# Hybrid attention and MLP layer: latent heads multiplied by their norm weights before the norm

### What is the reference?

```python
qb = (rms_norm(mq_a, mla_q_a_norm[l]) @ mla_w_uq[l]).reshape(B, S, MLA_HEADS, MLA_QK_DIM)
kv = (rms_norm(mkv_a, mla_kv_a_norm[l]) @ mla_w_ukv[l]).reshape(
    B, S, MLA_HEADS, MLA_NOPE_DIM + MLA_V_DIM)
k_nope, vb = kv[..., :MLA_NOPE_DIM], kv[..., MLA_NOPE_DIM:]
k_rope = jnp.broadcast_to(mk_r[:, :, None, :], (B, S, MLA_HEADS, MLA_ROPE_DIM))
kb = jnp.concatenate([k_nope, k_rope], axis=-1)
qb = rms_norm(qb, mla_q_norm[l])      # y * g, y = x * rsqrt(mean(x*x) + EPS)
kb = rms_norm(kb, mla_k_norm[l])
qb = jnp.concatenate([qb[..., :MLA_NOPE_DIM], apply_rope(qb[..., MLA_NOPE_DIM:], cos_r, sin_r)], axis=-1)
kb = jnp.concatenate([kb[..., :MLA_NOPE_DIM], apply_rope(kb[..., MLA_NOPE_DIM:], cos_r, sin_r)], axis=-1)
```

### What does the change do?

GpSimd multiplies ScalarE's copies of the latent queries and keys by the norm weights into `lh`, in three operations, and VectorE then multiplies all of `lh` by the inverse roots in one. In the body the three operations stand behind `latent_roots`; in the drain their places differ a little, and the rotations of the last two tiles stand directly behind their norms.

```diff
--- before.py
+++ after.py
@@ -572,7 +572,7 @@
     B_PE, R_PE, C_PE, D_PE = 3, 3, 2, 2
     N_ACT, N_POOL, N_DVE = 6, 3, 12
     H_ACT, H_DVE = 7, 5
-    L_ACT, L_POOL, L_DVE = 4, 3, 10
+    L_ACT, L_POOL, L_DVE = 4, 5, 8
     W_DVE, V_POOL = 6, 4
     sems = list(E["sems"])
     with ExitStack() as c:
@@ -916,12 +916,17 @@
                     st.link(pool.tensor_scalar(flat, flat, 1.0 / LD, EPS, ALU.mult, ALU.add))
                     st.link(pool.tensor_tensor(flat, flat, consts[:, 16:16 + 2 * LH], ALU.pow))
 
-                def latent_gains(t, st):
-                    wait(pool, l_dve, t.n * L_DVE + 6)
-                    st.link(pool.tensor_tensor(lh[:, :, :, :], lh[:, :, :, :],
-                                               g_lat[:, :, :].rearrange("p a (b d) -> p a b d", b=1)
-                                               .broadcast_to([P, 2, LH, LD]), ALU.mult))
-                    st.end()
+                def query_gains(t, st):
+                    wait(pool, l_act, t.n * L_ACT + 1)
+                    wait(pool, l_turned, (t.n - 1) * D_PE + 1)
+                    st.add(pool.tensor_tensor(lh[:, 0, :, :], lq[:, :, :], over_heads(g_lat[:, 0, :], LH), ALU.mult))
+
+                def key_gains(t, st):
+                    wait(pool, l_act, t.n * L_ACT + 3)
+                    wait(pool, l_turned, t.n * D_PE)
+                    wait(pool, kr_kept, t.n + 1)
+                    st.add(pool.tensor_tensor(lh[:, 1, :, 0:LN], lkv[:, :, 0:LN], over_heads(g_lat[:, 1, 0:LN], LH), ALU.mult))
+                    st.add(pool.tensor_tensor(lh[:, 1, :, LN:], over_heads(kr[:, t.b, :], LH), over_heads(g_lat[:, 1, LN:], LH), ALU.mult))
 
                 def constant_row():
                     pool.memset(R["k_lo"][LD:LD + 1, :, :].bitcast(F32), 1.0).then_inc(R["k_filled"], 1)
@@ -938,14 +943,18 @@
                     value_lows(tb)
                     l = Chain(pool, l_pool, tb.n, L_POOL)
                     latent_roots(tb, l)
+                    query_gains(tb, l)
+                    key_gains(tb, l)
+                    l.end()
                     scale_probs(tb)
-                    latent_gains(tb, l)
                     E["split_m_lo"](pool, 3)
                     value_lows(tc)
                     l = Chain(pool, l_pool, tc.n, L_POOL)
+                    query_gains(tc, l)
                     latent_roots(tc, l)
+                    key_gains(tc, l)
+                    l.end()
                     scale_probs(tc)
-                    latent_gains(tc, l)
 
                 def body(i, s):
                     t = tile_at(i, s - 1)
@@ -970,7 +979,9 @@
                         value_lows(t)
                         st = Chain(pool, l_pool, t.n, L_POOL)
                         latent_roots(t, st)
-                        latent_gains(t, st)
+                        query_gains(t, st)
+                        key_gains(t, st)
+                        st.end()
                 steps(pool, body, drain, None, lambda: O["gpsimd_means"](pool))
 
             @block.scalar
@@ -1059,7 +1070,7 @@
 
                 def take_queries(t, st):
                     wait(ac, up_made, t.n * C_PE + 1)
-                    wait(ac, l_dve, (t.n - 1) * L_DVE + 6)
+                    wait(ac, l_pool, t.n * L_POOL)
                     st.add(ac.activation(lq[:, :, :], pB[:, 0:LH * LD].rearrange("p (h d) -> p h d", d=LD), ACT.Copy))
 
                 def square_queries(t, st):
@@ -1311,8 +1322,8 @@
 
                 def rotate_latents(t):
                     l = Chain(dve, l_dve, t.n, L_DVE)
-                    l.k = 6
-                    wait(dve, l_pool, t.n * L_POOL + 3)
+                    l.k = 4
+                    l.settle()
                     wait(dve, tab_l_loaded[t.b], 16 * (t.pair + 1))
                     tab = tab_l[t.b]
                     hs = LR // 2
@@ -1361,13 +1372,9 @@
                                       ALU.subtract).then_inc(m_lo_done, 1)
 
                 def norm_latents(t, l):
-                    wait(dve, l_pool, t.n * L_POOL + 2)
-                    wait(dve, l_turned, t.n * D_PE)
-                    wait(dve, kr_kept, t.n + 1)
-                    l.add(dve.tensor_tensor(lh[:, 0, :, :], lq[:, :, :], over_width(stat_l[:, 0, :], LD), ALU.mult))
-                    l.add(dve.tensor_tensor(lh[:, 1, :, 0:LN], lkv[:, :, 0:LN], over_width(stat_l[:, 1, :], LN), ALU.mult))
-                    l.add(dve.tensor_tensor(lh[:, 1, :, LN:], over_heads(kr[:, t.b, :], LH),
-                                            over_width(stat_l[:, 1, :], LR), ALU.mult))
+                    wait(dve, l_pool, (t.n + 1) * L_POOL)
+                    heads = lh[:, :, :, :].rearrange("p a h d -> p (a h) d")
+                    l.add(dve.tensor_tensor(heads, heads, over_width(stat_l[:, :, :].rearrange("p a h -> p (a h)"), LD), ALU.mult))
 
                 def drain(ta, tb, tc):
                     n = Chain(dve, n_dve, tc.n, N_DVE)
@@ -1402,10 +1409,10 @@
                     E["add"](dve, y_bank[0], 1, 0)
                     norm_latents(tb, l)
                     E["split_m_lo"](dve, 2)
+                    rotate_latents(tb)
                     w = Chain(dve, w_dve, tc.n, W_DVE)
                     row_max(tc, w)
                     prob_low(tb)
-                    rotate_latents(tb)
                     E["add"](dve, y_bank[1], 1, 1)
                     below_max(tc, w)
                     l = Chain(dve, l_dve, tc.n, L_DVE)
@@ -1415,8 +1422,8 @@
                     latent_low(tb, 0, pC, l_hi, l_lo)
                     E["add"](dve, y_bank[1], 2, 1)
                     norm_latents(tc, l)
+                    rotate_latents(tc)
                     latent_low(tb, 1, pD, l_hi, l_lo)
-                    rotate_latents(tc)
                     prob_low(tc)
                     E["add"](dve, y_bank[0], 3, 0)
                     latent_low(tc, 0, pC, last_hi, last_lo)
```

### What does the profiler show before the change?

How to read it: one execution, slowest core, us unless ns; L and a number is a source line. 1 busy time by engine, 2 the same in 40 slices (tenths; PEclk the granted TensorE clock), 3 DMA queues, 4 the chain that set the end, 5 groups by cost and what they waited for, 6 DMA issues and landing times.

```text
span 2135.4 us, 30825 instructions
## 1 busy us (share of the span) xinstructions
PE 2093.7 (98%) x9992; PEld 1735.3 (81%) x9992; DVE 1411.2 (66%) x2095; ACT 1038.9 (49%) x1854; POOL 1102.9 (52%) x899
## 2 busy tenths in 40 slices
PE   8999999899999999989999999999999999999999
PEld 7899999777777777778888888888888888888887
DVE  6788888977666655696667896666635644354463
ACT  6666666567767767643333543333333222222221
POOL 3566666645475757586666576666346600020220
PEclk9999999999999999999999999999999999999999
DMA  6232333788585756764444744443777853244363
GB/s 243 63 110 84 96 112 114 221 256 251 180 261 171 233 175 197 266 198 152 143 162 163 258 161 153 162 162 124 238 243 258 277 176 99 99 138 148 130 222 112
DMA packets 293471, 374.20 MB, mean 175 GB/s; under 512 B 27181, under 2 KB 187149, under 8 KB 291550
## 3 DMA queue, kind: packets, MB, share of 16 engines
q1 hardware_dynamic: 293342, 372.56, 54.2%
HBM read 247.28 MB, written 125.19 MB: 174 GB/s over the span
## 4 chain that ended last, share of the span: by engine, by line
PE 56%; DVE 0%; issue 0%
PE bank L128 56%; DVE f_w_lo L1940 0%; DVE f_r L2218 0%
## 5 line engine op out<-in xcount | busy, mean ns | idle before, releaser
L128 PE MATMUL bank<-f_t_hi,f_w_hi 128*128 128x512 f32 x896 | 349.6, 390 | 8.0 <-DVE f_w_lo L1940 2.7
L128 PE MATMUL bank<-f_t_hi,f_w_lo 128*128 128x512 f32 x896 | 348.8, 389 | 0.0
L128 PE MATMUL bank<-f_t_lo,f_w_hi 128*128 128x512 f32 x896 | 348.8, 389 | 0.0
L128 PE MATMUL bank<-f_w_hi,f_a_hi 128*128 128x512 f32 x896 | 348.7, 389 | 0.0
L128 PE MATMUL bank<-f_w_lo,f_a_hi 128*128 128x512 f32 x896 | 348.7, 389 | 0.0
L128 PE MATMUL bank<-f_w_hi,f_a_lo 128*128 128x512 f32 x896 | 348.7, 389 | 0.0
L2818 POOL TENSOR_TENSOR a_p_lo<-a_prob,a_p_hi 128x512 fp32r<-128x512 f32 (+1 forms) x192 | 229.5, 1206 | 153.9 <-DVE a_p_hi L2981 57.5
L2095 POOL TENSOR_TENSOR f_r<-f_r,f_y 128x512 f32<-128x512 f32 x24 | 42.0, 1788 | 325.1 <-DMA f_r<-s_x 325.1
L2197 DVE TENSOR_TENSOR f_a_lo<-f_a_raw,f_a_hi 128x1024 fp32r<-128x1024 f32 x112 | 160.3, 1431 | 73.0 <-ACT f_a_hi L2120 72.9
L128 PEld LDWEIGHTS bank<-f_t_hi,f_w_hi 128*128 128x128 f32 x896 | 168.2, 188 | 45.9 <-issue 9.1
L128 PEld LDWEIGHTS bank<-f_w_lo,f_a_hi 128*128 128x128 f32 x896 | 168.2, 188 | 34.9
(11 more groups left out here) (362 smaller groups left out, 4823.0 us busy)
## 6 DMA issues: line engine op xcount, KB each, us to landing
f_a_raw<-s_aop SPq DMA_DIRECT2D x112, 512.0 KB, 4.4
w_raw<-in_w_ff SPq DMA_DIRECT2D x64, 512.0 KB, 5.3
s_aop<-f_a SPq DMA_DIRECT2D x128, 256.0 KB, 4.4
s_aop<-f_s SPq DMA_DIRECT2D x96, 256.0 KB, 2.2
f_w_raw<-in_w_ff SPq DMA_DIRECT2D x64, 256.0 KB, 5.8
f_t_raw<-s_hop SPq DMA_DIRECT2D x14, 1024.0 KB, 8.3
f_r<-in_w_ff SPq DMA_DIRECT2D x48, 256.0 KB, 6.2
a_vals<-s_v SPq DMA_DIRECT2D x40, 264.0 KB, 5.0
```

Of the source, the lines that this page charges most:

```text
L128: ins = pe.matmul(out, a, b, start=(first and j == 0), stop=(last and j == n - 1))
```

### How fast was the old version?

| | before |
|---|---|
| measured, median of 3 | 2137.84 us (2137.68 to 2138.09) |
| profiled execution, its own time | 2137.18 us |
| its span in the trace | 2135.4 us |
| PE busy | 2093.7 us (98%) |
| DVE busy | 1411.2 us (66%) |
| POOL busy | 1102.9 us (52%) |
| ACT busy | 1038.9 us (49%) |
| 200 to 300 us: PE, DVE, POOL busy | 100.00, 87.78, 64.21 us of 100 |
| 400 to 500 us: PE, DVE, POOL busy | 93.18, 80.48, 50.80 us of 100 |

### What did the forecast say?

The prediction took TensorE, busy all the time between 100 and 300 us, as the bound, with a VectorE-GpSimd loop almost as long as a step. 2137.8 + 17 (steps) - 1 (drain) = 2153.8, predicted as 2154 us, range 2145 to 2161.

### What happened to the run time?

New time over old: 1.0108, so slower.

| | before | after |
|---|---|---|
| measured, median | 2137.84 us | 2162.38 us (2160.26 to 2164.24, 5 runs) |
| ratio after / before | | 1.0108, 95% interval 1.0097 to 1.0119 |
| span of the profiled execution | 2135.4 us | 2162.5 us |
| one step of the pipeline | 22.93 us | 24.31 us |

What follows compares the result with a forecast made beforehand.

Steps and rivals of the forecast that it cites:

- Which work lies on the loop: In each step, GpSimd's weights join the loop ahead of the norm: head sums start about 2.95 us behind the roots, 1.9 us later.
- The slack: In each step, 0.6 us between the low half of the probabilities and TensorE's use; the other 1.3 us stall TensorE.
- The number of steps: Steps 3 to 15 have the stall pattern: 13 x 1.3 = 17 us.
- The drain: In the drain TensorE waits only 1.1 us for latent heads, so it may give back about 1 us.
- The way to the other side: More loop slack, VectorE's operations shorter, no step stall, drain rotations save: 2136 us; chances within 0.2% 0.08, faster 0.04.

### Why was the prediction right, and one term of it wrong?

Forecast: 2154 us (2145 to 2161), slower with a chance of 0.88. Measured: 2162.38 us. The direction and the main mechanism were right. The time lies 1.4 us above the range.

**The main cause.** In every step of the pipeline GpSimd's three multiplications by the norm weights now stand between the inverse roots and the latent norm, and VectorE takes all its later work in order behind that norm: head sums, low halves of queries, keys and probabilities, and with them TensorE's next score. VectorE waits 2.39 us in each step, and the step grew from 22.93 to 24.31 us. With the steps alone put back to the old form the kernel took 2143.05 us, so the steps hold 19.3 of the 24.5 us. With all operations of the change kept, and only the next tile's head sums taken ahead of the norm, the step was 22.93 us again and the kernel took 2144.21 us.

**Which work lies on the loop: right.** I read that the head sums begin 1.05 us behind the roots before, and would begin 2.95 us behind them with the weights on the path. It was 3.10 us: 2.19 us until the weights end (279.58 to 281.77; estimated 2.0), and 0.91 us from there to the head sums (estimated 0.95).

**The slack: right.** I read 0.6 us between the end of the low half of the probabilities and TensorE's use of it, and forecast 1.3 us of stall per step. The steps grew by 1.38 us. The low half of the probabilities ended 6.95 us behind the roots before and 8.81 us after, 1.86 us later, so the slack was nearer 0.5 us. In the step that begins its score at 287.31 us TensorE waits 0.78 us for the low half of the keys, and a little later in the same score for that of the probabilities.

**The number of steps: nearly right.** 13 x 1.3 = 17 us was forecast and 19.3 measured. The twelve intervals between the first and the thirteenth maximum grew by 1.39 us each (91.80 to 367.00 us before, 96.19 to 388.04 us after: 16.65 us in all). The first maximum came at 96.19 us, against 94.14 to 94.67 in the three runs with steps of 22.93 us, so the first stall brings 1.5 to 2.1 us. The rest, about 1 us, is not placed.

**The drain: wrong.** The step of the prediction that failed is "the drain may give back about 1 us". It costs 4 us. I looked at the one wait for the latent heads themselves (1.1 us) and took the earlier rotations for a gain. I didn't ask what now stands behind them. In the changed drain VectorE takes tile 15's rotation, too, ahead of the low half of tile 14's keys, and tile 15's norm, which stood ahead of it already, now waits for weights that GpSimd writes only after TensorE has transposed tile 14's keys out of the same buffer. The timeline of the kernel after:

```profile
442.23 0.74 POOL L928 TENSOR_TENSOR p_lh<-p_lkv,p_g_lat 128x256 f32<-128x256 f32 x1 [1.55 <-PE p_pD L1595]
...
443.42 2.64 DVE L1377 TENSOR_TENSOR p_lh<-p_lh,p_stat_l 128x768 f32<-128x768 f32 x1 [1.03 <-POOL p_lh L929]
...
447.54 0.56 DVE L1366 TENSOR_TENSOR p_l_lo<-p_pD,p_l_hi 128x384 fp32r<-128x384 f32 x1
...
448.15 1.77 PE L1618 MATMUL p_pD<-ident,p_prob 128*128 128x128 f32 x8 [3.39 <-DVE p_l_lo L1366]
```

TensorE's transposes wait 3.39 us for that low half. They also need the scaled probabilities, ready at 443.34 + 1.90 = 445.24 us, so the low half alone holds them for 2.9 us. Two more things are in the 4 us. The norm takes 2.64 us here and 0.96 us in the steps, and these 1.7 us lie on the path (before, the first of the norm's three operations was longer here too, 1.02 us against 0.56). And behind the wait the granted clock is 0.60 from 448 to 450 us and 0.55 from 450 to 452 us, where it stays at 1.00 in this part of the drain of the kernel before. With the low half moved ahead of the norm, and the steps in their old form, the kernel took 2138.82 us against 2143.05 without the move and 2139.11 for the kernel before beside it. With the drain alone put back to its old order the kernel took 2161.57 us, hardly less than the whole change: TensorE then waited 2.0 us for the low half, behind a norm that still waited for the weights, and 1.2 us for tile 14's rotated heads. 17 + 4 instead of 17 - 1 would have given 2158.8 us, inside the range; most of the rest is the steps, 19.3 us where 17 was forecast.

**The way to the other side: wrong.** The strongest way to a time near the old one was that VectorE's operations run shorter when GpSimd works at other times. There is such an effect, but it is small in a step: the multiplication of 16 columns behind the head sums (line 1255 before, 1266 after) takes 0.17 us instead of 0.38, 0.2 us against 2.05 us of delay. In the drain it went the other way, with the norm of 2.64 us.

### What carries over to other kernels?

When work moves from behind an operation to in front of it, ask first which loop of engines the operation closes. An engine that is busy for 52% of the span can still set the pace of a step, and work that was free behind a result costs its time ahead of it, less what slack the loop has. If the moved work can't go elsewhere, give the engine that waits something to do that doesn't need the result, as the head sums here. And an operation moved up in an engine's order pushes down all that it passes: look for who waits for those.

### What did the runs show of the hardware that I had not expected?

**A VectorE operation with two inputs in SBUF waits out a GpSimd operation.** In the changed drain, timeline:

```profile
443.34 1.90 POOL L906 TENSOR_TENSOR p_prob<-p_prob,p_sums 128x1024 f32<-128x1024 f32 x1
443.42 2.64 DVE L1377 TENSOR_TENSOR p_lh<-p_lh,p_stat_l 128x768 f32<-128x768 f32 x1 [1.03 <-POOL p_lh L929]
```

The norm begins 0.08 us after GpSimd's scaling and takes 2.64 us instead of 0.96. It ends 0.82 us after GpSimd's operation, about its own length. The same in each step of the changed kernel: the sum over 4 columns at line 1362 takes 0.91 us (275.99 to 276.90) while the scaling runs from 274.98 to 276.88, though the same operation took 0.16 us in the drain of the kernel before. By the Trainium skill, page "SBUF — State Buffer", sections "Who interferes with whom" and "Summary: rules for kernel authors", a DVE instruction with two SBUF inputs contends with a GpSimd instruction that reads SBUF, and the one that came second is blocked until the first ends. The trace agrees. In the steps this wait was there before the change, too (1.10 us at line 1351). In the changed drain it counts, since the low half for which TensorE waits stands behind the norm. With that low half ahead of the norm, the norm of 2.63 us is still there and the kernel takes 2138.82 us.

**The clock fell behind waits of 1.8 to 1.9 us.** In the kernel after, TensorE waits 0.8 to 1.1 us at the start of each score and a little more inside it, and the granted clock stays at 1.00 in the steps. With GpSimd's multiplication of the query weights done twice per tile the wait at the start of the score is 1.80 to 1.91 us in nine of the twelve steps between the first and the thirteenth maximum, and in each of the nine the clock then drops to its lower level, 1.2 GHz (0.50 from 304 to 306 us, and back at 1.00 from 308 us on). In the other three steps the wait is 1.41, 1.63 and 1.62 us, and the clock stays up. The drop costs 1.1 to 1.5 us in such a step, as much as the added operation itself or more. So the price of a stall is not linear: 1.0 us more of GpSimd work per tile cost 2190.88 - 2162.38 = 28.5 us, 2.2 us for each of 13 steps. The Trainium skill, page "TensorE: Matmul & The Clock Gate", section "🎯 Why this matters for your kernels", advises against idle gaps of more than about 3 us between bursts. Here shorter ones were enough, and the measurement decides. The wait of 3.39 us in the drain of the kernel after, with the clock at 0.60 behind it, fits the page.
